# A PEER decoder layer on eight cores: the rows of half of the peer_v gathers go to places ranked on the chip

**Profiler page.** How to read it: one execution, slowest core, us unless ns; L and a number is a source line. 1 busy time by engine, 2 the same in 40 slices (tenths; PEclk the granted TensorE clock), 3 DMA queues, 4 the chain that set the end, 5 groups by cost and what they waited for, 6 DMA issues and landing times.

```text
span 438.6 us, 7494 instructions; the slowest of 8 cores (434.0 to 438.6 us)
## 1 busy us (share of the span) xinstructions
PE 346.9 (79%) x3174; PEld 231.1 (53%) x3174; DVE 174.1 (40%) x361; ACT 168.9 (39%) x294; POOL 96.3 (22%) x91
## 2 busy tenths in 40 slices
PE   0476899978997999887547657789999997878754
PEld 0444768756876777351212326478757655545300
DVE  4962253465469786220103789967200000000000
ACT  3731132128537885100102113487646654444200
POOL 2210000007800000000000228226455543332000
PEclk9999699999999999868675567699999998999888
DMA  8999999999999999999999999999999999999982
GB/s 242 332 337 332 337 342 335 323 336 331 344 345 335 325 332 347 340 340 349 340 342 322 320 340 297 324 343 340 339 341 344 338 300 341 344 339 339 347 299 84
DMA packets 23047, 142.83 MB, mean 326 GB/s; under 512 B 4689, under 2 KB 5346, under 8 KB 6151
## 3 DMA queue, kind: packets, MB, share of 16 engines
q1 hardware_dynamic: 11996, 83.27, 55.8%
q0 software_dynamic: 9216, 58.46, 39.2%
q10 hardware_dynamic: 1802, 0.63, 0.7%
HBM read 150.72 MB, written 0.28 MB: 344 GB/s over the span
## 4 chain that ended last, share of the span: by engine, by line
DMA 58%; PE 31%; ACT 2%; SPq 2%; DVE 2%; issue 2%; POOL 1%; another core or an unknown queue 1%; ACTq 0%; POOLq 0%; DVEq 0%
DMA ring<-in_tiles 42%; PE bank L748 10%; DMA slot<-in_peer_u,rows_once 9%; DMA slot<-in_peer_v,rows_once 8%; PE bank L758 5%; PE bank L441 4%; PE bank L794 2%; PE bank L455 2%; PE bank L427 1%; DVE ring_lo L1074 1%; PE bank L428 1%; PE bank L431 1%; PE bank L658 1%; SPq L396 1%
## 5 line engine op out<-in xcount | busy, mean ns | idle before, releaser
L1004 ACT COPY rowsT<-bank 128x512 f32<-128x512 f32 x128 | 67.2, 599 | 41.0 <-PE bank L748 33.4
L748 PE MATMUL bank<-consts,slot 128*128 128x128 f32 x512 | 67.8, 288 | 14.7 <-DMA slot<-in_peer_u,rows_once 7.9
L748 PEld LDWEIGHTS bank<-consts,slot 128*128 128x128 f32 x512 | 59.4, 148 | 36.0 <-issue 18.2
L427 PE MATMUL bank<-h_hi,w_hi 128*128 128x256 f32 x128 | 38.8, 303 | 26.2 <-DVE ring_lo L1074 26.2
L794 PE MATMUL bank<-slot,acted 128*32 128x512 f32 x256 | 37.9, 667 | 11.4 <-DMA slot<-in_peer_v,rows_once 11.2
L1488 POOL DMA_INDIRECT slot<-in_peer_v,rows_once x32 | 34.5, 1079 | 47.5 <-PE bank L748 35.7
L839 ACT CAST w_hi<-ring 128x1024 fp32r<-128x1024 f32 x24 | 24.2, 1044 | 52.8 <-DMA ring<-in_tiles 51.2
L427 PEld LDWEIGHTS bank<-h_hi,w_hi 128*128 128x128 f32 x128 | 26.4, 206 | 32.3 <-DVE ring_lo L1074 18.8
L1428 DVE TENSOR_TENSOR acted<-acted,own_weight 128x32 f32<-128x32 f32 x32 | 5.2, 212 | 95.7 <-ACT acted L1018 95.7
L455 PE MATMUL bank<-ring,hnT 128*32 128x256 f32 x256 | 27.9, 592 | 15.4 <-DMA ring<-in_tiles 14.7
L1488 POOL DMA_INDIRECT slot<-in_peer_u,rows_once x28 | 31.3, 1117 | 33.6 <-PE bank L748 9.2
(11 more groups left out here) (291 smaller groups left out, 487.3 us busy)
## 6 DMA issues: line engine op xcount, KB each, us to landing
ring<-in_tiles SPq DMA_DIRECT2D x76, 1024.0 KB, 30.2
xT<-in_xT SPq DMA_DIRECT2D x4, 512.0 KB, 7.1
small<-in_small SPq DMA_DIRECT2D x1, 922.0 KB, 24.6
bias<-bias_rows ACTq DMA_DIRECT2D x4, 128.0 KB, 14.8
slot<-in_peer_v,rows_once POOLq DMA_INDIRECT x32
slot<-in_peer_u,rows_once POOLq DMA_INDIRECT x28
out<-y_rows SPq DMA_DIRECT2D x1, 256.0 KB, 2.1
consts<-in_const SPq DMA_DIRECT2D x1, 193.0 KB, 13.6
```

The source lines that it names most:

```text
L427: pe.matmul(dst, hi[:, at], h_hi[:, c], start=(c == 0), stop=False)
L748: mm = pe.transpose(bank[:, b, P * (c % 4):P * (c % 4 + 1)], slot[SLOT_OF[n]][:, P * c:P * (c + 1)], eye)
L1004: act.copy(rowsT[:, i % TURNED, 4 * b:4 * (b + 1)].rearrange("p c r -> p (c r)"), bank[:, b])\
```

**Timings so far.**

| what | value |
|---|---|
| time before, median of 3 runs | 441.01 us (440.11 to 442.84) |
| profiled execution, its own time | 440.4 us |
| its span, first to last instruction (slowest, core 3) | 438.6 us |
| spans of the eight cores | 434.1, 434.4, 434.0, 438.6, 434.8, 437.6, 438.2, 437.7 us |
| busy share on core 3: TensorE, VectorE, ScalarE, GpSimd | 79%, 40%, 39%, 22% |
| moved by DMA on core 3 | 142.83 MB, of which gathers 58.46 MB |
| gathers: packets | 9216 |

**Reference program.**

```python
def peer(h, w_query, sub_keys, expert_u, expert_v):
    q = jnp.einsum('btd,dq->btq', h, w_query).reshape(b_, t_, PEER_HEADS, 2, PEER_HALF)
    s = jnp.einsum('bthpc,pkc->bthpk', q, sub_keys).astype(jnp.float32)
    s1, i1 = lax.top_k(s[..., 0, :], PEER_TOPK)
    s2, i2 = lax.top_k(s[..., 1, :], PEER_TOPK)
    cand = (s1[..., :, None] + s2[..., None, :]).reshape(b_, t_, PEER_HEADS, PEER_TOPK * PEER_TOPK)
    ...
    top_s, pos = lax.top_k(cand, PEER_TOPK)
    ids = jnp.take_along_axis(cand_id, pos, axis=-1)
    g = jax.nn.softmax(top_s, axis=-1).astype(h.dtype)
    ...
        a = gelu(jnp.einsum('nd,nkd->nk', hx, expert_u[e])) * ge
        return jnp.einsum('nk,nkd->nd', a, expert_v[e])
```

**Patch.** A lane is a group of 8 partitions with equal bits 2, 3, 4 and 6 of the partition number; there are 16. For each lane the rows dropped are counted (`dup` is 1 where a row is dropped): those of `peer_u` and of `peer_v` items 0 to 15 in one number, those of `peer_v` items 16 to 31, negated, in another. The lanes are ranked by both, and the source lane of a rank in the second goes to the lane of the same rank in the first. A one-hot 128x128 matrix `move` carries the row numbers of items 16 to 31 (once) and the weights `acted` of these items (two items per product) to the new partitions. `peer_v` items 16 to 31 are then gathered by the moved list and multiplied by the moved weights. In the diff's parts that are left out, buffers are declared, `dup` is kept for both units of 16 items, and two pairs of semaphores are merged into one each.

```diff
...
+LANES = 16
+RANK_STEPS = (13, 16, 18)
...
+            def sum_lanes():
+                pe.wait_ge(rank_ready, 1)
+                for k in range(2):
+                    at = LOST_AT + LANES * k
+                    mm = pe.matmul(bank[:, FAR_BANK, at:at + LANES], lost[:, k:k + 1].broadcast_to([P, P]), in_lane[:],
+                                   start=True, stop=True)
+                mm.then_inc(rank_summed, 1)
+            def spread_spots():
+                pe.wait_ge(rank_ready, 2)
+                pe.matmul(bank[:, FAR_BANK, SPOT_AT:SPOT_AT + P], spot[:, 0:1].broadcast_to([P, P]), eye, start=True,
+                          stop=True).then_inc(rank_summed, 1)
+            def move_rows():
+                pe.wait_ge(rank_ready, 3)
+                pe.matmul(bank[:, FAR_BANK, LIST_AT:LIST_AT + HALF], move[:], rows_far[:], start=True, stop=True)\
+                  .then_inc(rank_summed, 1)
+            def move_weights(q):
+                pe.wait_ge(weight_ready, 2 * q + 2)
+                if q == HALF // 2:
+                    pe.wait_ge(rank_ready, 4)
+                else:
+                    pe.wait_ge(moved_ready, q - HALF // 2)
+                at = OWN * (2 * q - HALF)
+                pe.matmul(bank[:, FAR_BANK, at:at + 2 * OWN], move[:], acted[:, 2 * q:2 * q + 2].rearrange("p i t -> p (i t)"),
+                          start=True, stop=True).then_inc(moved_out, 1)
             def add_experts(i):
                 n = GATHER_AT["v", i]
-                pe.wait_ge(weight_ready, i + 1)
+                if i < HALF:
+                    pe.wait_ge(weight_ready, i + 1)
+                else:
+                    pe.wait_ge(moved_ready, (i - HALF) // 2 + 1)
+                mine = acted[:, i] if i < HALF else moved[:, i - HALF]
                 pe.wait_ge(rows_in[SLOT_OF[n]], 16 * TURN[n])
                 for j in range(QUARTERS):
-                    mm = pe.matmul(bank[OWN * j:OWN * (j + 1), Y_BANK], acted[:, i], slot[SLOT_OF[n]][:, 512 * j:512 * (j + 1)],
+                    mm = pe.matmul(bank[OWN * j:OWN * (j + 1), Y_BANK], mine, slot[SLOT_OF[n]][:, 512 * j:512 * (j + 1)],
                                    start=(i == 0), stop=(i == ITEMS - 1), skip_group_check=True)
                 mm.then_inc(v_used, 1)
...
                        sum_dots((i - 3) // 2)
+                        if i - 5 >= HALF:
+                            move_weights((i - 5) // 2)
                     if i in HOME_STEPS:
                         bring_home(HOME_STEPS.index(i))
+                    if i in RANK_STEPS:
+                        (sum_lanes, spread_spots, move_rows)[RANK_STEPS.index(i)]()
                 else:
                     add_experts(i)
                     if i == ITEMS - U_AHEAD:
                         take_dots(HALF - 1)
                     if i == ITEMS - U_AHEAD + 1:
                         sum_dots(HALF - 1)
+                        move_weights(HALF - 2)
+                    if i == ITEMS - U_AHEAD + 2:
+                        move_weights(HALF - 1)
...
+            def count_lost():
+                dve.tensor_scalar(low_bits[:, 1:2], low_bits[:, 0:1], 2, 7, ALU.logical_shift_right, ALU.bitwise_and)
+                dve.tensor_scalar(low_bits[:, 2:3], low_bits[:, 0:1], 6, 3, ALU.logical_shift_right, ALU.logical_shift_left)
+                link(dve.tensor_scalar(low_bits[:, 3:4], low_bits[:, 0:1], 35, None, ALU.bitwise_and))
+                link(dve.tensor_tensor(low_bits[:, 2:3], low_bits[:, 1:2], low_bits[:, 2:3], ALU.bitwise_or))
+                link(dve.tensor_copy(low_f[:], low_bits[:, 2:4]))
+                dve.tensor_scalar(in_lane[:], con("iota"), low_f[:, 0:1], None, ALU.is_equal)
+                dve.tensor_copy(rows_far[:], rows_once[:, HALF:])
+                dve.tensor_reduce(lost_part[:, 0:2], dup[:], AX.X, ALU.add)
+                link(dve.tensor_reduce(lost_part[:, 2:3], dup[:, 0, 0:WHOLE_ITEMS], AX.X, ALU.add))
+                dve.tensor_scalar(lost[:, 1:2], lost_part[:, 1:2], -1.0, None, ALU.mult)
+                link(dve.scalar_tensor_tensor(out=lost[:, 0:1], in0=lost_part[:, 0:1], scalar=2.0, in1=lost_part[:, 1:2],
+                                              op0=ALU.mult, op1=ALU.add))
+                dve.tensor_tensor(lost[:, 0:1], lost[:, 0:1], lost_part[:, 2:3], ALU.subtract).then_inc(rank_ready, 1)
+            def rank_lanes():
+                dve.wait_ge(rank_summed, 1)
+                sums_ = bank[:, FAR_BANK, LOST_AT:LOST_AT + 2 * LANES].rearrange("p (k e) -> p k e", k=2)
+                link(dve.scalar_tensor_tensor(out=lane_key[:], in0=sums_, scalar=float(LANES),
+                                              in1=along(con("iota"), 2, LANES), op0=ALU.mult, op1=ALU.add))
+                link(dve.tensor_tensor(lane_hit[:], lane_key[:], along(in_lane[:], 2, LANES), ALU.mult))
+                link(dve.tensor_reduce(lane_own[:], lane_hit[:], AX.X, ALU.add))
+                link(dve.tensor_tensor(lane_hit[:], lane_key[:], over(lane_own[:], 2, LANES), ALU.is_gt))
+                link(dve.tensor_reduce(lane_rank[:], lane_hit[:], AX.X, ALU.add))
+                dve.scalar_tensor_tensor(out=spot[:], in0=lane_rank[:], scalar=float(P),
+                                         in1=low_f[:, 1:2].broadcast_to([P, 2]), op0=ALU.mult, op1=ALU.add)\
+                   .then_inc(rank_ready, 1)
+                dve.wait_ge(rank_ready, 2)
+            def match_spots():
+                dve.wait_ge(rank_summed, 2)
+                dve.tensor_scalar(move[:], bank[:, FAR_BANK, SPOT_AT:SPOT_AT + P], spot[:, 1:2], None, ALU.is_equal)\
+                   .then_inc(rank_ready, 1)
+            def list_moved():
+                dve.wait_ge(rank_summed, 3)
+                dve.tensor_copy(rows_moved[:], bank[:, FAR_BANK, LIST_AT:LIST_AT + HALF]).then_inc(rank_ready, 1)
+            def weights_moved(q):
+                dve.wait_ge(moved_out, q - HALF // 2 + 1)
+                at = OWN * (2 * q - HALF)
+                dve.tensor_copy(moved[:, 2 * q - HALF:2 * q - HALF + 2].rearrange("p i t -> p (i t)"),
+                                bank[:, FAR_BANK, at:at + 2 * OWN]).then_inc(moved_ready, 1)
             for i in range(ITEMS):
+                if i == 3:
+                    count_lost()
+                if i == 12:
+                    rank_lanes()
+                if i == 14:
+                    match_spots()
+                if i == 16:
+                    list_moved()
+                if i >= HALF + 4 and i % 2 == 0:
+                    weights_moved(i // 2 - 2)
                 dve.wait_ge(acted_ready, i + 1)
                 mine = acted[:, i].rearrange("p (a m) -> p a m", a=2)
                 dve.tensor_tensor(mine, mine, by_token[:, :, :, i], ALU.mult).then_inc(weight_ready, 1)
+            weights_moved(HALF - 2)
+            weights_moved(HALF - 1)
             dve.wait_ge(v_used, ITEMS)
             dve.tensor_tensor(y_rows[:], bank[:, Y_BANK], x2[:], ALU.add).then_inc(y_out, 1)
...
+            pool.iota(low_bits[:, 0:1], [[1, 1]], base=0, channel_multiplier=1).then_inc(lanes_set, 1)
             for n, (kind, i) in enumerate(GATHERS):
                 if (kind, i) == ("u", 0):
                     pool.wait_ge(ids_ready, 1)
                 if kind == "u" and i in (WHOLE_ITEMS, HALF):
                     pool.wait_ge(once_ready, i // HALF + 1)
+                if (kind, i) == ("v", HALF):
+                    pool.wait_ge(rank_ready, 4)
...
+                    rows = rows_moved[:, i - HALF:i - HALF + 1] if kind == "v" and i >= HALF else rows_once[:, i:i + 1]
                     pool.indirect_dma_start(slot[SLOT_OF[n]][:], None, peer_u if kind == "u" else peer_v,
-                                            bass.IndirectOffsetOnAxis(ap=rows_once[:, i:i + 1], axis=0),
+                                            bass.IndirectOffsetOnAxis(ap=rows, axis=0),
                                             bounds_check=EXPERTS - 1, oob_is_err=False)\
...
```

More of the change, by code:

```diff
@@ L260, in peer_layer @@
         late_f = sb("late_f", H + 2 * K + 704, [P, HALF])
-        dup = sb("dup", H + 2 * K + 768, [P, HALF])
+        dup = sb("dup", H + 2 * K + 768, [P, UNITS, HALF])
+        R = C + 6 * K
+        low_bits = sb("low_bits", H + 2 * K + 896, [P, 4], I32)
+        low_f = sb("low_f", H + 2 * K + 928, [P, 2])
+        in_lane = sb("in_lane", R + 64, [P, LANES])
+        lost = sb("lost", R + 128, [P, 2])
+        lost_part = sb("lost_part", R + 160, [P, 3])
+        lane_key = sb("lane_key", R + 192, [P, 2, LANES])
+        lane_hit = sb("lane_hit", R + 320, [P, 2, LANES])
+        lane_own = sb("lane_own", R + 448, [P, 2])
+        lane_rank = sb("lane_rank", R + 480, [P, 2])
+        spot = sb("spot", R, [P, 2])
+        rows_far = sb("rows_far", R + 512, [P, HALF])
+        rows_moved = sb("rows_moved", R + 576, [P, HALF], U32)
+        move = sb("move", R + K, [P, P])
+        moved = sb("moved", G, [P, HALF, OWN])
```

(24 more changed lines are left out.)

**Forecast.** From about 400 us on, only transfers were taken to set the end. 441.0 us before, less 3.4 for evener engines, plus 0.3 for added work, gave about 437.8 us; predicted were 437.6 us, between 434.4 and 441.2.

**After the run.** Faster: a run takes 0.66% less time than it did.

| | before | after |
|---|---|---|
| time, median of 30 runs each | 441.11 us | 438.21 us |
| ratio after / before (95% interval) | | 0.9934 (0.9921 to 0.9948) |
| profiled execution: spans of cores 0 to 7, us | 434.1, 434.4, 434.0, **438.6**, 434.8, 437.6, 438.2, 437.7 | 433.3, 430.5, 431.8, 435.0, 434.2, 435.1, 433.6, **435.5** |

The kernel is 0.66% faster, 2.9 us. All eight spans of the profiled executions fall, by 0.6 to 4.6 us, and another core is the slowest.

A forecast was written before the change was run, and what follows sets the result against it.

The forecast's parts named there:

- What bounds the end: From about 400 us on only transfers set the end: 34.76 us of peer_v gathers, then four products, residual addition and store.
- The lane formula: In all gathers an engine keeps its partitions, and the change's formula names them; assumed, as no row read shows it.
- The size of what can be gained: End of peer_v gathers on the slowest core: 6.6 us come from uneven engines, some half goes, 3.4 us.
- The added work: Tiny VectorE steps and twelve small TensorE products (2 to 4 us), mostly off the path; 0.3 us taken for all.
- The way to the slower side: If the lane formula mismatches the engines, lists are dealt at random, the worst engine gets some 3 us longer: 445 us.

**Why the prediction was right, and where it was not.**

Forecast were 437.6 us, in a range of 434.4 to 441.2 us, and 438.21 us were measured. (The terms, 441.0 - 3.4 + 0.3, give 437.9 us; the 437.6 us forecast are 0.3 us less.) The main cause is the one forecast: the change shares the rows to be fetched more evenly over the 16 DMA engines. With everything that it adds but no row moved, the kernel took 442.02 us beside 442.03 us for the kernel before (ratio 0.9991, 0.9970 to 1.0012). With the rank order of one side turned round, it was 0.43% slower (0.22 to 0.65%).

**What bounds the end.** The prediction had only transfers set the end from 400 us on. That held for core 7, the slowest of the profiled execution: its last wait is still one for a peer_v gather, and its last product starts at 431.25 us, where on core 3 before it started at 434.29. It did not hold for core 3, which after the change is nearly as often the slowest: there TensorE worked without a wait for a gather from 425.00 to 431.8 us, at a granted clock of 0.50 up to 430 us, while the transfers were all but done at 428 us (DMA share 0.10, then 0.00). The rows of its last items had come in close together, and so TensorE's products became the end there.

**The lane formula.** The prediction took on trust that an engine keeps the partitions that agree in bits 2, 3, 4 and 6. No record names the engine of a packet, but the runs bear it out: the sign of the ranking turns the sign of the effect (0.66% faster, 0.43% slower), and groups by bits 0, 1, 2 and 6 give only a third to a half of it (ratio 0.9977, beside 0.9934 and 0.9952). The kernel that drops one partition of each such lane in turn, in which all engines finish within 4 us (DMA share 1.02 in 424 to 428 us, 0.03 in 432 to 436), tells less: it drops 7 to 10 rows of every partition, so that groups by bits 0, 1, 2 and 6 would drop 60 to 68 rows each and be nearly even too. Against blocks of eight neighbouring partitions it does speak: they would drop 56 or 76 rows, an estimated 8 us apart (20 rows of 8 KB at a sixteenth of 340 GB/s). The Trainium skill, "DMA: Bandwidth & Descriptors", section "The descriptor swizzle", has engine = 8 * (partition >> 6) + ((partition >> 2) & 7) for one transfer to 128 partitions; that is the same grouping, and these runs of indirect gathers agree with it, by the ratios just given.

**The size of what can be gained.** This step failed, though the time came out near. On the slowest core the engines' shares after 420 us add up to an even end at 427.7 us, the last wait ended at 434.29 us, and the prediction put all 6.6 us between them down to uneven engines and then let half of it go, since only a quarter of the gathers moves. The first part was far too much and the second too little, and by luck they made up for each other. A distance of that kind stays with even engines: with 58.47 MB on every core and each lane dropping the same number of rows, core 6's shares add up to 420 + 0.76 x 14 = 430.6 us, and its last product began at 434.27 us, 3.6 us later. A second kernel of this kind gathers 57.68 MB on every core. It ran on a second, slower chip beside the kernel before and the changed one; the spans that follow are medians of a core's executions there. The two even kernels give a line for a core's end by its bytes, 441.3 us at 57.68 MB and 2.9 us per MB. By it, unevenness cost core 3 before the change an estimated 445.4 - 443.6 = 1.8 us, not 6.6. It cost core 6 446.0 - 440.7 = 5.3 us, core 5 3.0, core 1 2.4, core 4 1.0, and cores 0, 2 and 7 under 0.3 us or nothing. The changed kernel lies on that line in all eight cores, within -1.6 and +1.2 us, on average 0.4 us below it. The line is worked out from two points and used down to 56.27 MB, and a core's span varies by about 1 us from one execution to the next. It is no clean floor either: in the even kernels the last products of most cores took 1.6 to 1.94 us at the lower granted clock, where in the changed kernel most took 1.07, so an even kernel at the full clock would end an estimated 0.9 us earlier or more (1.93 - 1.07). The mean of the eight spans lay 1.6 us above the line before the change and 0.4 us below it after. With a floor an estimated 1 to 2 us lower, 2.0 us of 2.6 to 3.6 us went: more than half of the unevenness, though only a quarter of the gathers was moved. Whether nearly all of it went is not shown; core 6 still lies 1.2 us above the line.

**Why it is 2.9 us and not more.** The slowest core decides. Before, cores 3 and 6 were the slowest in all 28 executions counted on the chip on which the kernel before took 442.03 us, 11 and 17 times, and in 9 of 12 on the second, slower chip. Core 6 gathers only 57.49 MB, so unevenness put it there, and it gained 4.1 us by the change (446.0 to 441.9). Then cores 3 and 7 set the end, in 9 of 10 executions on the second chip and in 30 of the 32 executions of the changed kernel beside the 438.21 us. They gather the most bytes, 58.46 and 58.64 MB, and there was little to even out in them: core 3 gained 2.0 us, core 7 nothing (443.2 and 443.6 us). Most of what is left of the difference between cores goes with their bytes, which a permutation cannot change.

**The added work.** It was forecast at 2 to 4 us of TensorE and 0.3 us on the path. The products took 4.8 us on core 3, in twice as many records as the source has calls, and the kernel with no row moved shows no cost, though its interval (-0.3 to +0.1%) is too wide to tell 0.3 us from nothing. The moved list was ready at 352.1 us and the first moved gather was issued at 358.9 us, so no gather waited for it.

**The way to the slower side.** For a lane formula that does not match the engines, the prediction named a random deal of long and short lists and 445 us, 4 us above the kernel before. The formula fits, so it did not come. Its price was wrong too, and in sign: with groups by bits 0, 1, 2 and 6 the kernel took 440.95 us, 1.0 us less than the kernel before by the ratio (0.9977). Even with the worst order of ranks it was only 1.9 us slower.

**What to carry to other kernels.**

Where rows are dropped from gathers by their partition, the end depends on how the dropped rows fall on the DMA engines as well as on the bytes of the core; a DMA share that trails off over the last 16 us (0.76, 0.28, 0.13, 0.03 in stretches of 4 us) is a sign of it. Before such a tail is priced, take off what an even kernel would leave of it (here 2 to 4 us), and do it for every core: the gain is what the slowest core gains until the next one sets the end. A test pattern that evens the engines must keep each core's bytes, or its verdict is about bytes too.

**What the runs showed of the hardware that was not expected.**

**TensorE can meet its last items at the lower clock.** The timeline of core 3 with even engines and 58.47 MB on every core (start us, us, what) has the last three items at 1.93 or 1.94 us each, at a granted clock of 0.50, the lower of the two levels, 1.2 GHz (ahead of it a stretch, with the clock, DMA share and GB/s at its end):

```profile
428.00:432.00 4.00, 3.54 (x20) 0.46 (x16) 0.00 (x0) 0.00 (x0) 0.00 (x0) 0.50 0.09 39
```

```profile
426.25 1.93 PE L852 MATMUL bank<-slot,moved 128*32 128x512 f32 x8 [1.55 <-DMA slot<-in_peer_v,rows_moved]
...
428.43 1.93 PE L852 MATMUL bank<-slot,moved 128*32 128x512 f32 x8 [0.25 <-DMA slot<-in_peer_v,rows_moved]
...
430.55 0.23 PEld L852 LDWEIGHTS bank<-slot,moved 128*32 128x32 f32 x8 [1.92 <-issue]
430.58 1.94 PE L852 MATMUL bank<-slot,moved 128*32 128x512 f32 x8 [0.22 <-DMA slot<-in_peer_v,rows_moved]
```

The products of an item took 1.07 us on core 7 after the change, at 1.00. There TensorE had waited between them, too, so these lines do not show why the clock is low in one kernel and high in the other:

```profile
428.00:430.00 2.00, 1.51 (x16) 0.27 (x16) 0.00 (x0) 0.00 (x0) 0.00 (x0) 1.00 0.40 168
```

```profile
429.48 1.07 PE L851 MATMUL bank<-slot,moved 128*32 128x512 f32 x8 [0.49 <-DMA slot<-in_peer_v,rows_moved]
...
431.25 1.07 PE L851 MATMUL bank<-slot,moved 128*32 128x512 f32 x8 [0.70 <-DMA slot<-in_peer_v,rows_moved]
```

With even engines, 2.15 to 2.18 us from one item to the next and gaps of 0.22 to 0.25 us, TensorE and not the transfers set the pace of the last items of core 3. The same was seen on core 3 of the changed kernel, where four items ran from 425.00 to 431.8 us. This is part of what stays between the even end and the last product. How much of it, was not tried.
